# Other places for streamed weights, rounding by pairs of tiles, an earlier third pair and a last unit by tiles, in a hybrid attention and convolution block

**Trace summary.** One profiled execution on the slowest core, in us unless ns is written; L12 is line 12 of the kernel. 1 busy time (PEld: TensorE's weight loads), 2 busy tenths in 40 slices (PEclk: granted clock), 3 DMA queues, 4 the chain that ended last, 5 costly groups with the idle time before them and its releaser, 6 DMA issues.

```text
span 685.4 us, 7289 instructions; the slowest of 8 cores (678.3 to 685.4 us)
## 1 busy us (share of the span) xinstructions
PE 537.9 (78%) x2614; PEld 246.2 (36%) x2614; DVE 162.5 (24%) x273; ACT 125.4 (18%) x196; POOL 22.7 (3%) x31
## 2 busy tenths in 40 slices
PE   2999999899899999798997666666666665657565
PEld 2888873233137777333332112121212121212111
DVE  2655449546532110431111010010100100000000
ACT  3433322241224211222111010100100100000000
POOL 0100002301030000000000000000000000000000
PEclk9999999899999999899999999999999999999999
DMA  7999939997599999999999999999999999999994
GB/s 206 289 344 343 343 123 300 339 326 260 202 315 339 320 331 309 322 339 340 341 344 321 345 341 340 341 336 339 341 345 341 337 339 332 349 343 343 337 332 144
DMA packets 30531, 216.29 MB, mean 316 GB/s; under 512 B 3424, under 2 KB 3552, under 8 KB 4576
## 3 DMA queue, kind: packets, MB, share of 16 engines
q1 hardware_dynamic: 30272, 215.23, 93.4%
q10 hardware_dynamic: 224, 0.59, 0.4%
HBM read 215.29 MB, written 0.52 MB: 315 GB/s over the span
## 4 chain that ended last, share of the span: by engine, by line
PE 38%; SPq 35%; DMA 16%; DVE 5%; issue 4%; ACT 1%; DVEq 0%; ACTq 0%
SPq L482 35%; PE bank L1070 12%; PE bank L1198 12%; DMA w_raw<-in_w_down 10%; DMA w_raw<-in_w_gate 5%; PE bank L1262 2%; PE bank L1277 2%; PE bank L1263 2%; PE bank L1264 2%; PE bank L1210 2%; DMA w_raw<-in_w_k 1%; DVE rot_a L803 1%; DVE k_ssq L796 1%; PE bank L1112 1%; PE bank L1167 1%
## 5 line engine op out<-in xcount | busy, mean ns | idle before, releaser
L1198 PE MATMUL bank<-w_raw,fn 128*64 128x512 f32 x704 | 164.9, 599 | 65.4 <-DMA w_raw<-in_w_up 33.8
L1198 PE MATMUL bank<-w_raw,hid 128*64 128x512 f32 x352 | 86.7, 612 | 50.3 <-DMA w_raw<-in_w_down 50.3
L1198 PEld LDWEIGHTS bank<-w_raw,fn 128*64 128x64 f32 x704 | 50.7, 136 | 171.1 <-issue 170.9
L601 ACT ACTIVATE bottom<-bank 64x512 f32<-64x512 f32 x42 | 24.9, 594 | 360.9 <-PE bank L1198 338.3
L1198 PEld LDWEIGHTS bank<-w_raw,hid 128*64 128x64 f32 x352 | 25.7, 138 | 110.5 <-issue 110.5
L1198 PE MATMUL bank<-w_raw,own 128*64 128x512 f32 x256 | 65.0, 635 | 0.0
L1070 PE MATMUL bank<-wh,xh 128*128 128x512 f32 x128 | 50.2, 404 | 12.8 <-ACT wh L575 12.8
L1070 PE MATMUL bank<-w_lo,xh 128*128 128x512 f32 x128 | 48.7, 389 | 0.0
L1070 PE MATMUL bank<-wh,w_lo 128*128 128x512 f32 x128 | 48.7, 389 | 0.0
L999 DVE TENSOR_TENSOR resid<-bank,resid 64x512 f32<-64x512 f32 x12 | 8.2, 681 | 168.2 <-PE bank L1198 168.2
L810 DVE TENSOR_TENSOR u_nat<-bank,bottom 64x512 f32<-64x512 f32 x11 | 7.5, 683 | 108.1 <-ACT bottom L601 108.1
(11 more groups left out here) (140 smaller groups left out, 388.9 us busy)
## 6 DMA issues: line engine op xcount, KB each, us to landing
w_raw<-in_w_gate SPq DMA_DIRECT2D x44, 1024.0 KB, 33.0
w_raw<-in_w_up SPq DMA_DIRECT2D x44, 1024.0 KB, 32.6
w_raw<-in_w_down SPq DMA_DIRECT2D x44, 1024.0 KB, 33.9
w_raw<-in_w_in SPq DMA_DIRECT2D x32, 1024.0 KB, 15.3
w_raw<-in_w_out SPq DMA_DIRECT2D x16, 1024.0 KB, 12.0
w_raw<-in_w_v SPq DMA_DIRECT2D x8, 1024.0 KB, 14.3
w_raw<-in_w_k SPq DMA_DIRECT2D x7, 1024.0 KB, 20.7
w_raw<-in_x_rows SPq DMA_DIRECT2D x4, 1024.0 KB, 8.2
```

Source lines behind the costliest of these rows:

```text
L601: act.activation(bottom[:, n % 2, :], bank[OWN:P, BANK[b], :], ACT.Copy).then_inc(s_bottom, 1)
L1198: ins = pe.matmul(bank[rows, BANK[b], :], operand[:, skip + k, 0:OWN], w[:, kk * NB:(kk + 1) * NB], start=k < 2, stop=k >= tiles - 2)
```

**Timings so far.**

- median of 2 runs: 686.14 us (685.83 to 686.46)
- the profiled execution: 687.0 us
- its span on the slowest core (7): 685.4 us (cores: 678.3 to 685.4)
- busy, share of the span: TensorE 78%, its weight load 36%, VectorE 24%, ScalarE 18%, GpSimd 3%
- moved: 216.29 MB, mean 316 GB/s

**Task.**

```python
xn = rms_norm(x, attn_norm_w)
proj = xn @ w_in                       # 2048 x 6144: q, k, v (1024 each), gates b, c and h (1024 each)
q, k = rope(rms_norm(q)), rope(rms_norm(k))          # 8 heads, two halves of 64 each
p = softmax(mask(q @ k.T / 8))         # per head and half; keys up to the query's chunk of 64
attn = rms_norm((p[0] - lam * p[1]) @ v) * (1 - lam_init)
conv = gate_b * causal_conv3(gate_c * h)
x = x + concat(attn, conv) @ w_out     # 2048 x 2048
fn = rms_norm(x, ffn_norm_w)
x = x + (silu(fn @ w_gate) * (fn @ w_up)) @ w_down   # 2048 x 5632, twice, and 5632 x 2048
```

**Modification.** It has four parts.

1. *Places.* `res` serves as a place to the end, instead of up to O0.0. `khi` 0 serves for one turn between the key tiles and the B blocks, and again from X3 on; `khi` 1 serves from C0.2 on, instead of from X3. `kt` 1 serves from the attention's scores on, as `kt` 0 did, instead of from V7. What lay there moves: z to the areas of `own` and `mix`, `u_nat` to the mask's, `r_sq` to the rotary table's, `hid_nat` to `mix`'s, and the two rotation buffers by 2 KB. SyncE waits for the last key rotation ahead of `khi` 1's first load.
2. *Rounding of x's rows* goes by two tiles (eight steps of 128 x 1,024) instead of four (four steps of 128 x 2,048), in two buffers of 4 KB.
3. *Order.* ScalarE runs the third pair's exponentials ahead of the copies of C1's low and edge rows. VectorE adds up C1 and makes the first half's rest behind the fourth pair's combination, instead of behind the third's.
4. *The end.* For the last 60 units SyncE also waits until the unit 6, 5, 4 or 3 ahead (3 for the last fifteen) has landed. The last unit, D3.10, comes in four transfers of one tile each, with a semaphore each; its second tile alone goes to the lower rows, the other three to the upper ones. So the lower rows are copied and added while the last two tiles are on their way, and one add follows the last matmul.

```diff
-PLACES += [("res", 0, DONE["K3"], UNIT_OF["O0.0"])]
-PLACES += [("kt", 0, AFTER_SCORES, UNITS)]
+PLACES += [("res", 0, DONE["K3"], UNITS)]
+PLACES += [("khi", 0, KT, UNIT_OF["B0.0"]), ("khi", 1, DONE["C0.2"], UNITS)]
+PLACES += [("kt", n, AFTER_SCORES, UNITS) for n in range(2)]
 PLACES += [("qq", n, AFTER_SCORES, UNIT_OF["G1.0"]) for n in range(2)]
-PLACES += [("khi", n, DONE["X3"], UNITS) for n in range(2)]
+PLACES += [("khi", 0, DONE["X3"], UNITS)]
 PLACES += [("rot", n, DONE["X3"], UNITS) for n in range(2)]
-PLACES += [("kt", 1, DONE["V7"], UNITS)]
...
+NEAR_END = 60
+def in_flight(u):
+    return 3 + (UNITS - 1 - u) // 15
...
-    z = [at(f"z{n}", kt + (8 + 2 * n) * K, [P, HEADS, OWN]) for n in range(4)]
+    z = [at(f"z{n}", o, [P, HEADS, OWN]) for n, o in enumerate([own_area + 2 * n * K for n in range(3)] + [mix_area + 2 * K])]
...
+                if PLACES[n][:2] == ("khi", 1) and TURN[u] == 1:
+                    sp.wait_ge(s_kadd, 2 * ST)
+                if u >= UNITS - NEAR_END:
+                    sp.wait_ge(*landed(ORDER[u - in_flight(u)]))
...
+                if name == LAST:
+                    for kk in range(UK):
+                        c = slice(kk * NB, (kk + 1) * NB)
+                        sp.dma_start(dst[:, c], src[:, c]).then_inc(s_last[kk], 16)
+                else:
+                    sp.dma_start(dst, src).then_inc(s_raw[n], 16)
...
             exp(1, 1)
+            exp(2, 0)
+            exp(2, 1)
             copy_bottom("C1")
             edge_out("C1")
-            exp(2, 0)
-            exp(2, 1)
             a_round(0)
...
-            def rows_round(m):
+            def rows_round(p):
+                m, d = p // 2, slice(p % 2 * 2 * P, (p % 2 + 1) * 2 * P)
                 act.wait_ge(*landed(f"X{m}"))
-                if m >= 2:
-                    act.wait_ge(s_used, DONE[f"X{m - 2}"])
+                if p < 2:
+                    act.wait_ge(s_used, AFTER_SCORES)
+                elif p % 2 == 0:
+                    act.wait_ge(s_z, 3 * (m - 1) + 2)
+                else:
+                    act.wait_ge(s_used, DONE[f"X{m - 1}"])
...
+            act.wait_ge(s_odd, 1)
+            act.wait_ge(s_evac, NTH[f"D{DB - 2}"])
+            act.activation(bottom[:, NTH[f"D{DB - 1}"] % 2, :], bank[OWN:P, BANK[f"D{DB - 1}"], :],
+                           ACT.Copy).then_inc(s_bottom, 1)
...
-                if p == 2:
-                    add_bottom(wide[0][:, :], "C1")
-                    a_rest(0)
+            add_bottom(wide[0][:, :], "C1")
+            a_rest(0)
             a_out(HP - 1)
...
+            dve.tensor_tensor(part, bottom[:, NTH[b] % 2, :], part, ALU.add).then_inc(s_res, 1)
+            dve.wait_ge(s_res, 3 * DB)
+            dve.wait_ge(s_used, DONE[LAST])
+            dve.tensor_tensor(part, bank[0:OWN, BANK[b], :], part, ALU.add).then_inc(s_evac, 1)
...
+            def last_unit(name):
+                b, m = name.split(".")
+                w = w_raw[place(name)]
+                for kk in range(UK):
+                    pe.wait_ge(s_last[kk], 16)
+                    k = UK * int(m) + kk
+                    rows = slice(OWN, P) if kk == 1 else slice(0, OWN)
+                    ins = pe.matmul(bank[rows, BANK[b], :], hid[:, k, 0:OWN], w[:, kk * NB:(kk + 1) * NB],
+                                    start=False, stop=kk in (1, UK - 1))
+                    if kk == 1:
+                        ins.then_inc(s_odd, 1)
+                return ins
...
-                pe.wait_ge(s_rlo, m + 1)
+                pe.wait_ge(s_rlo, k // 2 + 1)
```

More of the change, by code:

```diff
@@ L284, in build @@
     silu_g = at("silu_g", cv + 6 * K, [OWN, NB])
-    u_nat = at("u_nat", res, [OWN, NB])
-    hid_nat = at("hid_nat", res + 2 * K, [OWN, 2, NB])
-    r_sq = at("r_sq", res + 6 * K, [OWN, NB])
     own = at("own", own_area, [P, KT, OWN + EDGE])
@@ L303, in build @@
     ident = col("ident", [P, P])
-    mask = col("mask", [P, SEQ])
-    rope_k = col("rope_k", [P, 2, ST, DK])
+    mask_area, rope_area = region(2 * K), region(2 * K)
+    mask = at("mask", mask_area, [P, SEQ])
+    rope_k = at("rope_k", rope_area, [P, 2, ST, DK])
+    u_nat = at("u_nat", mask_area, [OWN, NB])
+    r_sq = at("r_sq", rope_area, [OWN, NB])
+    hid_nat = at("hid_nat", mix_area, [OWN, 2, NB])
     rope_q = col("rope_q", [P, 2, DK])
@@ L341, in build @@
     s_resid = sem("resid_loaded")
+    s_last = [sem(f"last_tiles_loaded{n}") for n in range(UK)]
+    s_odd = sem("last_odd_tile_used")
     s_out = sem("out_written")
@@ L697, in _ @@
                     z_out(2 * p + 1)
-                    if p % 2 == 1 and p // 2 + 2 < KT // UK:
-                        rows_round(p // 2 + 2)
+                    if p + 2 < PAIRS:
+                        rows_round(p + 2)
                     if p == 2:
@@ L961, in _, with rows_rest @@
             a_rest(1)
[L963 to L968, removed]
+            def rows_rest(p):
+                dve.wait_ge(s_rhi, p + 1)
+                n, d = place(f"X{p // 2}"), slice(p % 2 * 2 * P, (p % 2 + 1) * 2 * P)
+                lo = w_lo[n][:, :].rearrange("p (t d) -> p t d", t=ST)[:, :, d]
+                raw = w_raw[n][:, :].rearrange("p (t d) -> p t d", t=ST)[:, :, d]
+                dve.tensor_tensor(lo, raw, rows_hi[p % 2][:, :, :].bitcast(F32), ALU.subtract).then_inc(s_rlo, 1)
             def gate_b(b):
@@ L1004, in _ @@
             for kind, p in PAIR_STEPS:
-                if kind == "X" and p == 3:
-                    rows_rest(3)
-                    dve.wait_ge(s_resid, 16)
+                if kind == "X" and p >= 2:
+                    if p + 2 < PAIRS:
+                        rows_rest(p + 2)
+                    if p == 3:
+                        dve.wait_ge(s_resid, 16)
                 elif kind == "P" and p in (last_of("P0"), last_of("P1")):
@@ L1259, in x_tile @@
                     pe.wait_ge(s_edge, 4)
-                d = slice(kk * P, (kk + 1) * P)
+                d, d_hi = slice(kk * P, (kk + 1) * P), slice(k % 2 * P, (k % 2 + 1) * P)
+                hi = rows_hi[k // 2 % 2]
                 for t in range(ST):
-                    pe.matmul(dst, rows_hi[m % 2][:, t, d], a_hi[:, t, :, :], start=t == 0, stop=False)
-                    pe.matmul(dst, rows_hi[m % 2][:, t, d], a_lo[:, t, :, :], start=False, stop=False)
+                    pe.matmul(dst, hi[:, t, d_hi], a_hi[:, t, :, :], start=t == 0, stop=False)
+                    pe.matmul(dst, hi[:, t, d_hi], a_lo[:, t, :, :], start=False, stop=False)
                     ins = pe.matmul(dst, lo_rows[:, t, d], a_hi[:, t, :, :], start=False, stop=t == ST - 1)
@@ L1360, in _ @@
                         pe.wait_ge(s_hid_t, m + 1)
-                    unit(name, hid, FT).then_inc(s_used, 1)
+                    if name == LAST:
+                        last_unit(name).then_inc(s_used, 1)
+                    else:
+                        unit(name, hid, FT).then_inc(s_used, 1)
 def blocked(w, columns=NB, tiles=UK):
```

21 lines of the change are left out of this document (13 added, 8 removed).

**After the run.** The edit saved 1.7% of the run time.

The changed kernel took 674.8 us (median of 11 runs) beside 686.9 us for the kernel before (10 runs); the ratio is 0.9825, 95% interval 0.9785 to 0.9866, so 12.0 us less (9.2 to 14.8). A median counts every execution, while a ratio leaves out those in which cores of one die were held at a lower granted clock and took longer, so the two need not agree.

The account below looks back on a forecast made before the run. Bytes were taken to bound the kernel, with a starved stretch from 150 to 190 us. Places 6.2, exponentials 4.5, tail 1.5 and limit 0 sum to 12.2 us less: 673.9 us, 8 in 10 from 668 to 681.

Parts of the forecast that it names:

- Bound: From 355 to 550 us time is bytes, 3.09 us a load; earlier changes matter only if bytes start moving earlier.
- Theory B: The gain comes from the end, with the laggard relieved; the starved stretch is made up later anyway. No size given.
- Places, 6.2: At H1.3's end two more loads are issued than before, 3.09 us each: 6.2 us gained, bounds 3.1 and 7.
- Exponentials, 4.5: Before the third pair's turn, a 3.07 us TensorE stall and 1.45 of slow clock go: 4.5 us, 3.1 to 4.8.
- rival (b): Smaller gain: one place counts and the clock drops elsewhere, 7 us; time 679, or 683 with the throttle's 4; chance 0.2.
- Pairs, 0: Rounding x's rows by pairs of tiles adds ScalarE and VectorE work, but zero time; upper end 6 us lost.
- Tail, 1.5: Behind the last landing, 0.97 of matmul and 0.86 of add go, less 0.3 for small loads: net 1.5 us.
- Limit, 0: Fewer loads in flight over the last 60 units: gain and cost taken as 0, between -4 and +4 us.
- rival (a): Larger gain: laggard relieved (up to 4 us) or 210 to 300 us faster (3.5); time 666.4 to 670.4; chance 0.3.
- Rival (c): Slower: near the end, three loads in flight don't cover the way from landing to next first packet; 698 us; chance 0.04.
- (d): The third pair's turn still waits, for scores or maxima, and no clock is regained: time 678.5 us; chance 0.06.
- Transfer share in 150 to 190 us: Sign of being right: the transfer engines' busy share in this starved stretch, 0.70 before, comes near 0.85.

Follow-up runs that it names:

- experiment 7: Changed kernel without the wait limiting loads in flight in the last 60 units: 701.0 us, no ratio, beside 690.0; its table compares several kernels' full-clock executions.
- experiment 8: Changed kernel with two loads in flight in all of the last 60 units: 725.4 us, beside 690.0 for the changed kernel on that chip.

**Why the prediction came out as it did.**

673.9 us were forecast, against 674.8, and 12.2 us less, against 12.0; the range of 668 to 681 holds it. That the two agree so closely is in part luck: the places and the exponentials, 10.7 of the 12.2, are borne out, the tail's 1.5 came to about nothing, and the limit, taken at 0, seems to have given 1 to 2.4. By its steps:

- **Bound.** Bytes bound the kernel from about U3.1 on, and only what lets bytes move earlier counts. Right: 10.8 of 13.0 us are there at U3.1, and the last 60 loads take as long as before. Theory B falls as the account of the gain, though some 2 us of it may come from the end.
- **Places, 6.2.** Trace 5.9, time 5.1 (3.1 to 7.1); with one load ahead 2.8 in the trace, where the lower bound said 3.1. Right, and the rule's counts (V4 and X3 at H1.3's end) are those of the kernels.
- **Exponentials, 4.5.** H1.3 ends 4.5 us earlier; time 5.9 (3.6 to 8.2). Stall, clock and margin are as worked out on five cores. On cores 1, 2 and 6 the 1.45 us of slow clock were 1.65 us of a second stall instead, which the prediction, read from core 7, did not have. And the clock does fall elsewhere, as its low end and rival (b) feared, but behind H1.3, where it costs the loads nothing.
- **Pairs, 0.** Right: 1.0002 (0.9968 to 1.0036).
- **Tail, 1.5: this step missed.** The gain was taken as 0.97 + 0.86 = 1.83 and measured 1.2. The prediction had one matmul of 0.97 us behind the last landing; the matmuls end 1.38 us behind it, as three of the four go to the same rows one after another. It had the lower half's copy and add done before the last landing; the copy starts only then, and the last add comes right behind the lower rows' one, some 0.1 us later than the matmuls alone would let it. The cost was taken as 0.3, "a tenth of a load", and measured 1.1, inside the bounds of 0 and 3.1. Net it is about nothing in place of 1.5. The statement that would have shown it right, a tail 1.8 us shorter, is not met.
- **Limit, 0.** Right for the rate. The laggard seems to be relieved, as rival (a) had it, but by 1 to 2 us and not 4 (the table of experiment 7). By how much the limit alone moves the time is not resolved (0.9871, 0.9848 to 0.9895, without both end edits, 0.9858, 0.9818 to 0.9898, with the limit alone).
- **Rival (a)**'s other half, 3.5 us from a faster stretch 210 to 300 us, can't be there beside the sum: U3.1 came 10.8 us earlier where places and exponentials alone make 10.7. Rival (c) is excluded at three in flight (experiment 8 has it at two), (d) by the missing bracket at the turn.
- **Transfer share in 150 to 190 us**, near 0.85: 0.92 on core 6 and 0.86 to 0.93 on the others, so the forecast was somewhat low.

**What stays open.** The two end edits together, time against time, are 0.9871 to 0.9819, some 3.5 us, with intervals just apart (the one's lower end is 0.9848, the other's upper end 0.9844). It is no matter of cores at a lower clock: the table of experiment 7 leaves those out and has 676.7 against 673.0. Most of it goes with the limit there (2.4), which works on how far the cores and the engines drift apart and not on the rate. Four or five executions of each kernel are too few to hold that fast, and the landings of the one profiled execution show only 0.5 us behind U3.1 (321.8 to 321.3).

**What to carry to other kernels.**

Find the last point after which the kernel is bound by bytes, and count how many loads ahead of the old plan the new one is there: that number times the time of a load is what it gained here (2 x 3.09). A stall of TensorE in a stretch that waits for its steps cost more than its length, by the slow clock behind it (3.07 + 1.45) or by a second stall; look at more than one core before you say which. And at the end, what is taken off the tail must be set against what the last bytes lose by being cut up: the two cancelled here.

**What the hardware showed that was not expected.**

- Two loads of 1,024 KB in flight leave the engines busy 0.94 of the time at 296 GB/s, three fill them (0.99, 335).
- Four transfers of 256 KB instead of one of 1,024 KB: 1.1 us more behind a full queue, all of it with the first; a busy share of 0.89 went with 178 GB/s.
- Four matmuls to alternating halves of the rows take 1.94 us together; with one to the lower half and three to the upper, tile by tile as they land, the four take 2.75 (3.56 on core 6).
- With a deep queue the last of the sixteen engines trailed their mean by up to 8.6 us (a core's mean over fifteen loads); with three in flight by 2.2 at most.
- Two cores at a clock of 0.81 from 210 to 280 us, beside two of 0.99 and 1.00 on the same die, lost 9 and 12 us of transfers that the others did not lose.
- TensorE's slow stretch did not vanish with the stall; it moved from 175 us to 188, where it cost nothing.
